# Row norms of a transformer's last block applied to products instead of rows; x turned un-normalised, quarter by quarter

**Profiler page.** How to read it: one execution, slowest core, us unless ns; L and a number is a source line. 1 busy time by engine, 2 the same in 40 slices (tenths; PEclk the granted TensorE clock), 3 DMA queues, 4 the chain that set the end, 5 groups by cost and what they waited for, 6 DMA issues and landing times. The chain is left out here.

```text
span 1766.4 us, 29610 instructions
## 1 busy us (share of the span) xinstructions
PE 1353.6 (77%) x12412; PEld 910.8 (52%) x12412; DVE 547.3 (31%) x1166; ACT 353.3 (20%) x612; POOL 28.0 (2%) x54
## 2 busy tenths in 40 slices
PE   4999996666666766699677666576659978689998
PEld 2897673323232322499333232232238766568997
DVE  2576653100010101365310101010020566345554
ACT  2414421000000000343200000000030323254443
POOL 2010100000000000000000000000000000000000
PEclk8999998988788778799887878978879988789999
DMA  9986888999999999955899999999994410345540
GB/s 329 368 290 232 295 355 345 421 422 421 422 421 422 421 422 423 373 177 189 332 420 422 422 422 422 422 422 422 422 390 141 138 53 25 95 143 171 189 164 25
DMA packets 145053, 548.10 MB, mean 310 GB/s; under 512 B 9630, under 2 KB 77632, under 8 KB 95704
## 3 DMA queue, kind: packets, MB, share of 16 engines
q1 hardware_dynamic: 142336, 542.18, 78.2%
q10 hardware_dynamic: 1080, 4.16, 0.6%
q0 software_dynamic: 1568, 0.77, 0.4%
HBM read 546.03 MB, written 1.05 MB: 310 GB/s over the span
## 5 line engine op out<-in xcount | busy, mean ns | idle before, releaser
L731 PE MATMUL bank<-ring,scratch 128*32 128x256 f32 x3968 | 312.9, 464 | 162.7 <-DMA ring<-in_moe_w_up 114.9
L731 PEld LDWEIGHTS bank<-ring,scratch 128*32 128x32 f32 x3968 | 135.4, 128 | 324.1 <-DMA ring<-in_moe_w_up 174.7
L754 PE MATMUL bank<-ring,scratch 128*32 128x256 f32 x2048 | 158.5, 456 | 61.9 <-DMA ring<-in_moe_w_down 45.8
L625 PE MATMUL bank<-scratch_split,ring_split 128*128 128x256 f32 x1344 | 164.3, 284 | 8.3 <-DVE scratch_split L1551 4.8
L625 PEld LDWEIGHTS bank<-scratch_split,ring_split 128*128 128x128 f32 x1344 | 163.3, 193 | 10.4 <-issue 7.3
L1385 DVE COPY scratch<-bank 128x256 f32<-128x256 f32 x32 | 13.6, 425 | 454.7 <-PE bank L740 454.7
L754 PEld LDWEIGHTS bank<-ring,scratch 128*32 128x32 f32 x2048 | 67.5, 128 | 146.4 <-DMA ring<-in_moe_w_down 75.1
L1433 DVE TENSOR_TENSOR ring_split<-ring,ring_split 128x2048 fp32r<-128x2048 f32 x48 | 110.1, 2293 | 74.6 <-ACT ring_split L1943 74.5
L1925 ACT ACTIVATE scratch<-bank 128x256 f32<-128x256 f32 x32 | 12.3, 384 | 506.4 <-PE bank L731 506.4
L505 PE MATMUL bank<-ring,hT 128*128 128x256 f32 (+1 forms) x512 | 112.8, 381 | 0.9 <-DVE hT L1202 0.7
L505 PEld LDWEIGHTS bank<-ring,hT 128*128 128x128 f32 x512 | 97.5, 193 | 14.4 <-issue 1.9
(11 more groups left out here) (405 smaller groups left out, 1409.8 us busy)
## 6 DMA issues: line engine op xcount, KB each, us to landing
ring<-in_moe_w_up SPq DMA_DIRECT2D x128, 1024.0 KB, 26.8
ring<-in_moe_w_down SPq DMA_DIRECT2D x128, 1024.0 KB, 26.5
ring<-in_moe_w_gate SPq DMA_DIRECT2D x120, 1024.0 KB, 25.4
ring<-in_ada_w SPq DMA_DIRECT2D x48, 1024.0 KB, 8.8
ring<-in_w_ff SPq DMA_DIRECT2D x32, 1024.0 KB, 5.3
ring<-in_conv_w_in SPq DMA_DIRECT2D x12, 1024.0 KB, 11.9
ring<-in_attn_w_in SPq DMA_DIRECT2D x10, 1024.0 KB, 12.8
ring<-in_w_in SPq DMA_DIRECT2D x7, 1024.0 KB, 11.9
```

Of the source, the lines that this page charges most:

```text
L625: mm = nc.tensor.matmul(T[:, m * SEQ:(m + 1) * SEQ], wt[:, k, m * P:(m + 1) * P], ht[:, k, :], start=(k + i == 0), stop=(k == KD - 1 and i ...
L731: mm = nc.tensor.matmul(GU[32 * j:32 * j + 32, m * 256:(m + 1) * 256], xs[:, k % 2, 16 * k - k % 2 * 16:16 * k - k % 2 * 16 + 32], W[:, (k ...
L754: mm = nc.tensor.matmul(Y[32 * g:32 * g + 32, 0:256], actT[:, b, 32 * j:32 * j + 32], W[:, b * D + g * 256:b * D + (g + 1) * 256], start=( ...
```

**Old kernel.**

- median of three runs: 1771.62 us (1771.03 to 1772.2)
- profiled execution: 1768.24 us, span 1766.4 us
- PE busy: 1353.6 us, 77% of the span
- DVE busy: 547.3 us, 31%
- ACT busy: 353.3 us, 20%
- DMA: 310 GB/s over the span; 53, 25 and 95 GB/s in three of the last slices
- last block: from about 1309 us of the span to its end

**Task.**

```python
def block3(x, mem, ...):
    h = rmsnorm(x, norm_mix_g_2)                  # "n2"
    proj = h @ w_in                               # "in2": u, v, o, gates, c_q, c_kv, k_r
    ...                                           # mLSTM and causal attention
    x = x + concat(y_m, y_a) @ w_out              # "out2"
    h = rmsnorm(x, norm_x_g_2)                    # "n3"
    q = rmsnorm((h @ wq_x).heads, xq_norm_g_2)    # "qx", 4 heads of 128
    k = rmsnorm(kx.heads, xk_norm_g_2)
    p = softmax(q @ k.T * 128 ** -0.5)            # attention "c" over 256 memory rows
    x = x + (p @ vx) @ wo_x                       # "ox"
    h = rmsnorm(x, norm_ffn_g_2)                  # "n4"
    return x + relu(h @ w_ff1) ** 2 @ w_ff2       # "ff1", "ff2"

def rmsnorm(x, g):
    return x * rsqrt(mean(x * x, -1) + EPS) * g
```

**Change tried.**

- n2, n3, n4: x itself is turned, without the row's factor. For n3 and n4 a quarter of x is turned (`pe_turn_part`) as soon as its part of the residual is added, between the products of `out2` and of `ox`; the last two quarters follow the last product. For n2 a quarter is turned when its accumulator has been read. The squares are summed beside this.
- The factor of n2 (`rs2`) is put onto the products of `in2`, as they are copied out of PSUM; where the product is turned (in2.0, in2.1) it comes from `rbc`, a broadcast made by two small products. The transposes of `mem` move from ahead of in2.0 to behind in2.1.
- The factor of n3 (`rs3`) is put onto `qx`. The per-head norm of q (`qn`) isn't put onto its rows but becomes the scale of the softmax. `qx` is turned as soon as both its products are copied.
- The factor of n4 enters squared (`rs4`, so without a root) at the last addition to x. `h_hi` and `h_lo` are made straight from the PSUM tiles, by quarters in place of halves. The first two units of `ff1` and `ff2` are split earlier, ahead of the residual of `ox`.

```diff
+        def pe_turn_part(pe, name, u):
+            T = tile(pe, f"{name}.{u}")
+            for i in range(4):
+                k = 2 * u + i // 2
+                mm = nc.tensor.transpose(T[:, i * P:(i + 1) * P], x[:, i % 2, k * P:(k + 1) * P], ident)
+            done(f"{name}.{u}", mm)
...
# TensorE
+            for b in range(4):
+                copied(pe, f"moe_acc1.{b}")
+                pe_turn_part(pe, "n2", b)
+            pe_turned(pe, ("in2", 0), "in2.0", hT, KD, need="n2")
+            sig("r2_ready").take(pe)
+            T = tile(pe, "rbc")
+            for t in range(TT):
+                mm = nc.tensor.matmul(T[:, t * P:(t + 1) * P], rs2[:, t:t + 1].to_broadcast([P, P]), ident,
+                                      start=True, stop=True)
+            done("rbc", mm)
+            pe_turned(pe, ("in2", 1), "in2.1", hT, KD)
             pe_turn_rows_after(pe, "nm", mem_n)
-            pe_turn_rows_after(pe, "n2")
-            for u in range(2):
-                pe_turned(pe, ("in2", u), f"in2.{u}", hT, KD, need="n2" if u == 0 else None)
...
-            pe_turn_rows_after(pe, "n3")
+                if u >= 1:
+                    sig("x_ready").take(pe)
+                    pe_turn_part(pe, "n3", u - 1)
+            sig("x_ready").take(pe)
+            pe_turn_part(pe, "n3", 3)
             for u in range(2):
                 pe_natural(pe, ("qx", u), f"qx.{u}", hT, KD, 256, need="n3" if u == 0 else None)
-            sig("qx_ready").take(pe)
+            copied(pe, "qx.0")
+            copied(pe, "qx.1")
             pe_turn_rows(pe, "qxT", qx, 4)
...
             for u in range(4):
                 pe_natural(pe, ("ox", u), f"ox.{u}", oxT, 4, 256)
-            pe_turn_rows_after(pe, "n4")
+                if u >= 1:
+                    sig("x_ready").take(pe)
+                    pe_turn_part(pe, "n4", u - 1)
+            sig("x_ready").take(pe)
+            pe_turn_part(pe, "n4", 3)
...
# VectorE
-            norm_rows(x, xn, ss, 2)
+            turned("n2", hT, plain("norm_mix_g_2"), (2, 3))
+            sig("squares_ready").take(v)
+            step(V.tensor_reduce(rs2, pieces[:, :, 0:2], AX, ALU.add))
+            rms(rs2, [(0, 2, D)], "r2_ready")
...
-            norm_rows(x, xn, ss, 4)
-            turned("n3", hT, plain("norm_x_g_2"), (0, 2))
+            turned("n3", hT, plain("norm_x_g_2"), (3,))
+            sig("squares_ready").take(v)
+            step(V.tensor_reduce(rs3, pieces[:, :, 0:4], AX, ALU.add))
+            rms(rs3, [(0, 2, D)])
             for u in range(2):
                 T = product(v, f"qx.{u}")[:, :].rearrange("p (t n) -> p t n", t=2)
-                empty(v, f"qx.{u}", V.tensor_copy(qx[:, :, u * 256:u * 256 + 256], T))
-            give("qx_ready", norm4(qx, sqx))
-            turned("qxT", qxT, lambda k: (vcol("xq_norm_g_2"), None), (0,))
+                own = qx[:, :, u * 256:u * 256 + 256]
+                empty(v, f"qx.{u}", V.tensor_tensor(own, T, bc(rs3.unsqueeze(2), [P, 2, 256]), ALU.mult))
+                sq = sqx[:, 0:512].rearrange("p (t n) -> p t n", t=2)
+                step(V.tensor_tensor(sq, own, own, ALU.mult))
+                step(V.tensor_reduce(qn.rearrange("p (t h) -> p t h", t=2)[:, :, 2 * u:2 * u + 2],
+                                     sqx[:, 0:512].rearrange("p (t h n) -> p t h n", t=2, h=2), AX, ALU.add))
+            s2 = SC2["c"] ** 2
+            give("mean_ready", V.tensor_scalar(qn, qn, 1.0 / (P * s2), EPS / s2, ALU.mult, ALU.add))
+            sig("root_ready").take(v)
+            step(V.reciprocal(qn, qn))
             attend("c")
...
-            residual("ox", 4, None, "x_ready")
-            norm_rows(x, xn, ss, 4)
+            def rest_of_rows(quarters):
+                for b in quarters:
+                    T = product(v, f"n4.{b}")
+                    sig("h4_hi").take(v)
+                    for i in range(2):
+                        k = 2 * b + i
+                        ins = V.scalar_tensor_tensor(out=h_lo[:, k, :], in0=T[:, i * SEQ:(i + 1) * SEQ],
+                                                     scalar=vcol("norm_ffn_g_2", k), in1=h_hi[:, k, :],
+                                                     op0=ALU.mult, op1=ALU.subtract)
+                        if i == 0:
+                            step(ins)
+                    empty(v, f"n4.{b}", ins)
+                    give("h4_split", V.tensor_copy(st[:, 249:250], ident[:, 0:1]))
             rest_of_weights(1, 0)
-            turned("n4", hT, plain("norm_ffn_g_2"), (0, 2))
-            for half in (slice(0, 4), slice(4, 8)):
-                copied(v, f"n4.{half.start // 2 + 1}")
-                sig("h_hi").take(v)
-                give("h_split", V.tensor_tensor(h_lo[:, half, :], hT[:, half, :], h_hi[:, half, :], ALU.subtract))
             rest_of_weights(1, 1)
+            residual("ox", 4, None, "x_ready", beside=lambda: rest_of_rows((0, 1)))
+            rest_of_rows((2, 3))
+            sig("squares_ready").take(v)
+            step(V.tensor_reduce(rs4, pieces[:, :, 0:4], AX, ALU.add))
+            step(V.tensor_scalar(rs4, rs4, 1.0 / D, EPS, ALU.mult, ALU.add))
+            step(V.reciprocal(rs4, rs4))
...
-                give("out_ready", V.tensor_tensor(xs_, xs_, T[:, :], ALU.add))
+                give("out_ready", V.scalar_tensor_tensor(out=xs_, in0=T[:, :], scalar=rs4[:, t:t + 1], in1=xs_,
+                                                         op0=ALU.mult, op1=ALU.add))
...
# ScalarE
-            squares_of_x(4)
-            for half in (slice(0, 4), slice(4, 8)):
-                turned("n4", hT, plain("norm_ffn_g_2"), (half.start // 2 + 1,))
-                copied(s, f"n4.{half.start // 2}")
-                sig("h_hi").give(A.copy(h_hi[:, half, :], hT[:, half, :]))
             round_weights(1, 1)
+            for b in range(4):
+                T = product(s, f"n4.{b}")
+                for i in range(2):
+                    k = 2 * b + i
+                    ins = A.activation(h_hi[:, k, :], T[:, i * SEQ:(i + 1) * SEQ], ACT.Copy,
+                                       scale=vcol("norm_ffn_g_2", k))
+                sig("h4_hi").give(ins)
+            sig("x_ready").take(s, 4)
+            sig("squares_ready").give(piece_squares(range(4), 256))
```

More of the change, by code:

```diff
@@ L261, in stat @@
             return st[:, a:a + n]
+        rs2, rs3, rs4, qn = stat(2), stat(2), stat(2), stat(8)
         def vcol(name, k=0, n=1):
@@ L317, in build @@
         hm, oa = carve(S, 0, TT, 512), carve(S, 4, TT, 512)
+        rbc = carve(S, 41, SEQ)
         g_rows = carve(TB, TABLE["dft_cos"][0] / 256.0, 4, SEQ, parts=4)
@@ L621, in pe_turned_split @@
                 for k in range(KD):
-                    if n == 0 and m == 0 and k % 4 == 0:
-                        sig("h_split").take(pe)
+                    if n == 0 and m == 0 and k % (4, 2)[p] == 0:
+                        sig(("h_split", "h4_split")[p]).take(pe)
                     for i, (wt, ht) in enumerate(((hi, h[0]), (hi, h[1]), (lo, h[0]))):
@@ L1146, in build, with score_scale @@
         ATT = {"b": (lambda i: i % 2 + 1, oa), "c": (lambda i: 2, ox)}
+        def score_scale(i):
+            c = 4 * (i % 2) + i // 2
+            return qn[:, c:c + 1]
         def modulation(l, sub):
@@ L1295, in residual @@
                             between()
+                        if beside is not None and u == 2:
+                            beside()
             def scaled_router(l):
@@ L1605, in _, with row_scaled @@
             step(V.memset(vm[:, :, :, P:P + 1], 1.0))
-            turned("n2", hT, plain("norm_mix_g_2"), (0, 2))
+            T = product(v, "rbc")
+            empty(v, "rbc", V.tensor_copy(rbc, T[:, 0:SEQ]))
+            for u in range(2):
+                T = product(v, f"in2.{u}")[:, :].rearrange("p (k s) -> p k s", k=2)
+                empty(v, f"in2.{u}", V.tensor_tensor(u_pad[:, 2 * u:2 * u + 2, 3:SEQ + 3], T,
+                                                     bc(rbc.unsqueeze(1), [P, 2, SEQ]), ALU.mult))
             turned("nm", memT, plain("norm_mem_g_2"), (0, 2))
+            def row_scaled(dst, T, n):
+                return V.tensor_tensor(dst, T, bc(rs2.unsqueeze(2), [P, 2, n]), ALU.mult)
             for u in (2, 3):
@@ L1610, in _ @@
                 for t in range(TT):
-                    ins = V.tensor_copy(vm[:, t, 2 * (u - 2):2 * (u - 2) + 2, 0:P], T[:, t, :, :])
+                    ins = V.tensor_scalar(vm[:, t, 2 * (u - 2):2 * (u - 2) + 2, 0:P], T[:, t, :, :], rs2[:, t:t + 1],
+                                          None, ALU.mult)
                 empty(v, f"in2.{u}", ins)
             T = product(v, "in2.6")[:, :].rearrange("p (t n) -> p t n", t=2)
-            give("gate_cols", V.tensor_copy(gate_cols, T[:, :, 0:8]))
-            empty(v, "in2.6", V.tensor_copy(cq[:, :, 0:248], T[:, :, 8:256]))
+            give("gate_cols", row_scaled(gate_cols, T[:, :, 0:8], 8))
+            empty(v, "in2.6", row_scaled(cq[:, :, 0:248], T[:, :, 8:256], 248))
```

(78 more changed lines are left out.)

**After the run.** Change in run time: -1.5%.

| | before | changed |
|---|---|---|
| median | 1771.91 us (1770.09 to 1773.68, 6 runs) | 1744.42 us (1741.91 to 1746.29, 6 runs) |
| ratio | | 0.9852, 95% interval 0.9836 to 0.9868 |
| span of the profiled execution | 1766.4 us | 1742.3 us |

The account below looks back on a forecast made before the run. PE was taken to carry the last block's chain, stopping at each norm. Gains of 4.7 + 4.0 + 5.0 + 5.2 = 18.9 us, counted as 17.5 after possible losses, gave 1754 us, 8 times in 10 between 1748 and 1762.

Parts of the forecast that it names:

- PE carries the chain and stops at each norm: Last block: PE carries the chain and stops at each norm for VectorE and ScalarE; the change takes row normalising out.
- The transposes stay, at 0.9 us for a quarter of x: At the norms: transposes remain, 0.9 us a quarter; 3.7 us charged at n3, 3.7 at n4, 3.45 for mem.
- The products behind a stop cost the same afterwards: Last block, behind the norms: the products are the same, so no gain was counted for them.
- Ahead of the input products: 4.7 us: At n2: in2.0 starts 8.1 us earlier; mem transposes of 3.45 us now stand between products, leaving 4.7 us gained.
- At the query norm and the turned queries: 4.0 and 5.0 us: At n3: 7.7 less 3.7 for transposes gains 4.0 us; the 5.89 us wait before turned qx shrinks to 0.9, gaining 5.0.
- Ahead of the feed-forward stage: 5.2 us: At n4, from ox's end to ff1: 9.6 us less 3.7 for transposes is 5.9, less 0.7, so 5.2 us gained.
- The 0.7 us taken off for a later first relu: At n4: 0.7 us deducted, since weights are split ahead of the first residual and the squares delay the first relu.
- 1.4 us lost where VectorE's chain, now longer, leads PE between in2 and out2: Between in2 and out2: VectorE's slightly longer chain leads PE and may lose some gain, so 17.5 of 18.9 us counted.
- The strongest way to the other side, a lower clock for a denser PE: Feed-forward stage: denser PE gets a lower clock, 13% on 180 us or 23 us, time 1777; slower was given 0.03.

**Why the prediction had the direction and the stops right, and the size too small.**

**Main cause.** The kernel became 27.5 us faster by the medians (1771.91 to 1744.42) and 26 us by the ratio (0.9852, interval 0.9836 to 0.9868). TensorE carries the chain of the last block, and it now waits less at three norms while VectorE and ScalarE square, root and scale rows: its waits there shrank by 18.1 us. The rest is, by the rows, work that no longer stands behind such a stop and runs at full clock instead of half; at the query norm a run of its own shows this (below). With one part at a time put back into the changed kernel, the piece of the trace in which the part stands grew by 6.1 us (the norm ahead of the input products), 11.4 us (the norm ahead of the query product, with the head norm of q) and 8.0 us (the norm ahead of the feed-forward stage). That is 25.4 us together, and the other pieces moved by about 1 us or less, but for the one with the self-attention, which moved by up to 3 us, as it does between two executions of one kernel. So none is seen to take back what another gave.

The whole times agree, but more loosely: 1751.53, 1755.97 and 1751.83 us, medians of four runs each, which spread by 6 to 11 us. They lie 7.1, 11.5 and 7.4 us above the changed kernel's median, 26.0 us together. By the ratios to the kernel before (0.9905, 0.9927 and 0.9896) it would be 9.4, 13.3 and 7.8 us, together 30. That the first sum comes so near to the gain is partly luck.

**The prediction** was 1754 us, between 1748 and 1762, by a sum of 18.9 us less 1.4 for losses. Step by step:

- *PE carries the chain and stops at each norm.* Right. The waits of 4.18 us ahead of the turned rows at the query norm, 5.89 us ahead of the turned queries, and 4.18 and 1.75 us at the feed-forward norm became 0.60, 0.90, and 1.19 us in three waits. At the norm ahead of the input products three waits of 4.96, 2.30 and 2.66 us became one of 5.14. All together that is 18.1 us less, close to the sum.
- *The transposes stay, at 0.9 us for a quarter of x.* This is the step that failed. The price came from rows such as "1509.49 3.65 PE L492 ... x16", where the granted clock was 0.50: 16 transposes took 3.65 us there. In the changed kernel the transposes at the query and feed-forward norms and those of mem stand right behind products, at a clock of 1.00, and a quarter takes 0.43 us. The sum charged 3.7 us at the query norm, 3.7 us ahead of the feed-forward stage and 3.45 us for the turned mem; by start-to-start it was 1.7, 1.7 and 1.8. So 5.7 us too much was charged. Only the 16 transposes of x ahead of the input products still stand behind a wait, of 5.14 us; they took 2.92 us before and 3.67 after.
- *The products behind a stop cost the same afterwards.* This was assumed without a word, and failed for the same reason. The first two input products took 15.0 us without the broadcast between them, in place of 16.6; the query products 13.98 in place of 14.95; from the start of ff1 to the first ff2 product it was 11.9 us in place of 12.8. That is 3.4 us that the sum put at nothing.
- *Ahead of the input products: 4.7 us.* Measured 7.1. The start of in2.0 came nearly as forecast: 4.2 us behind the first addition into x, where 3.7 were reckoned.
- *At the query norm and the turned queries: 4.0 and 5.0 us.* Measured together 11.4. From the query products to the turned queries it was 20.9 us before and 14.9 after. Against this, the products ahead of the norm were 1.5 us slower, with a lower clock in the attention ahead of them, which the unchanged kernel showed as well in its second profile.
- *Ahead of the feed-forward stage: 5.2 us.* Measured 7.5. The 0.7 us taken off for a later first relu did not come: it began 6.2 us behind the start of ff1, where it was 7.1 before.
- *1.4 us lost where VectorE's chain, now longer, leads PE between in2 and out2.* No run shows such a loss. Four waits of PE for VectorE and ScalarE there were 1.21, 1.83, 3.95 and 4.44 us before and 1.22, 2.11, 3.99 and 4.44 us after. The length of the stretch tells nothing: 99.96 and 102.96 us in two profiles of the kernel before, 102.23 in the changed one.
- *The strongest way to the other side, a lower clock for a denser PE.* It did not come. The mean granted clock of the profiled execution was 0.875 before and 0.877 after, a difference within the spread of runs, and in 180 us of the feed-forward stage it was 0.99 and 1.00. No row shows the 13% behind this rival.

**How much of it is clock.** With nine to thirteen products that nobody reads put into three of the old waits, so that TensorE doesn't rest and the norms are not shortened, the kernel before took 1763.56 us in place of 1770.2 (ratio 0.997, interval 0.9956 to 0.9984). So about 5 us of the old time (2.8 to 7.8) was no wait at all but slow work behind waits. In the trace 4.0 us of it lies between the query norm and the product ox: 1.7 in the transposes of the norm, 0.9 in the query products, 1.4 behind them. The granted clock was 0.50 in the transposes behind the unfilled wait and 1.00 behind the filled one. The Trainium skill, page "TensorE: Matmul & The Clock Gate", Part 1, has the engine at 1.2 GHz when idle and released to 2.4 GHz by activity; these two stretches agree. The remaining part of the gain there, about 7 us, is the waits themselves, which shrank by 8.6 us, less the 1.5 us told above.

Ahead of the feed-forward stage the fillers gave nothing (36.60 us against 36.39, from the first product of ox to the first of ff2). The transposes were quicker by 1.7 us, and PE waited 1.7 us longer for VectorE's split rows. In the old order VectorE splits a unit of weights, 2.29 us, between the norm and the copies of the turned rows, so it was chiefly VectorE that set the start of ff1, and not the transposes. The change moves that split ahead of the residual and makes the rows' split by quarters; which of the two gives how much there, no run parts. At the input products no filler was put, so there the share of the clock is only read from the rows.

**What isn't the cause.** In the first pair of profiles the feed-forward stage seemed 2.7 us quicker after the change (173.35 to 170.69 us). A second profile of the unchanged kernel had 170.50. Why one execution ran its ff1 units at 5.65 us and all others at 5.46, both at a granted clock of 1.00, stays open. The 1.5 us between the 27.5 of the medians and the 26.0 of the trace need no cause: sets of runs differ by as much (medians of the kernel before of 1771.91, 1769.64 and 1770.2 us).

**What is left.** Ahead of the input products TensorE still waits 5.14 us. The last expert product ended at 1311.15, and VectorE began to add the experts' result to x at 1315.54, since the norm of the memory rows stands first in its list and waits 3.19 us for ScalarE's squares. Putting the additions first is the next thing to try; no run has tried it.

**What to carry to other kernels.**

A row's factor that commutes with a product needn't stand ahead of it: put it onto the product, into the softmax scale or into the last addition, and turn the raw rows as they come; here three such moves gave 6 to 7, 11 to 12 and 7.5 to 8 us, and none was seen to take from another. When work moves out of a stop to behind dense products, don't price it by its row in the stop: look at the granted clock of that row first, since here the same 16 transposes were 3.65 us at 0.50 and 1.9 us at 1.00, and look at the products right behind the stop too. Before a wait is filled or work on TensorE is made quicker, look at what the next engine's list holds there: ahead of the feed-forward stage, behind a split of 2.29 us on VectorE, transposes made 1.7 us quicker gave nothing. And take a second profile of the kernel before, before a small difference in a long stretch is explained.

**What the runs showed of the hardware beyond that.**

- Fp32 transposes of 128 x 128 went with the clock: 16 took 3.65 us at 0.50, 1.94 us at 1.00. The Trainium skill, page "TensorE: Matmul & The Clock Gate", Part 4, states that full clock doesn't engage for transpose mode; here transposes behind products ran at it, and the measurement decides. Whether transposes alone would raise the clock, no run shows.
- An fp32 product of 256 columns is recorded as two instructions, 0.43 us together at full clock; fillers sized by one of them were twice too long.
- The granted clock also differed where nothing was changed: in attention b of the unchanged kernel it was 0.76 in one execution and 0.51 in another, and the stretch of 100 us with it took 99.96 and 102.96 us. Over eight profiles the four with 0.75 to 0.78 took 99.5 to 100.5 us and the four with 0.51 to 0.56 took 102.2 to 104.6. What decides which one comes stays open.
